# Two layers written out, with the next layer's conditioning made early, parameters loaded in two parts and expert weights in 8 KB rows

### Which function is being tuned?

```python
def trunk_layer(x, cond, p, cache):
    ada = jax.nn.silu(cond) @ p['ada_w'] + p['ada_b']            # does not depend on x
    sh_m, sc_m, g_m, sh_f, sc_f, g_f = jnp.split(ada[:, None, :], 6, axis=-1)
    hm = rms_norm(x, p['norm_mix_w']) * (1.0 + sc_m) + sh_m
    m, st = token_mixer(hm, p, cache)      # one input projection, then gated DeltaNet | retention |
    x = x + g_m * m                        # neighbourhood attention | short convolution, one output projection
    hf = rms_norm(x, p['norm_ffn_w']) * (1.0 + sc_f) + sh_f
    x = x + g_f * hier_moe(hf, p)          # 32 experts, 1 group of 4, 2 of its 8 experts
    return x, st

# in the gated DeltaNet, per chunk, head and direction:
decay = jnp.exp(jnp.where(causal, gc[..., :, None] - gc[..., None, :], -jnp.inf))
low = jnp.where(strict, jnp.einsum('nbhcd,nbhed->nbhce', k * bt[..., None], k) * decay, 0.0)
t_inv = lax.linalg.triangular_solve(eye + low, ..., left_side=True, lower=True)
u = t_inv @ (v * bt[..., None])
attn = jnp.einsum('nbhcd,nbhed->nbhce', q, k) * decay
```

### Which lines change?

- The loops over the layers and over the quads' loads are written out.
- Three conditioning slots of layer 1 are loaded and multiplied in layer 0, ahead of, between and behind its mixers' work (`ada_next`); layer 1 begins without any conditioning slot.
- Constants and parameters come in two parts each. Layer 1's parameters are issued in layer 0's expert stage, behind quad 0.
- At the end of a layer the residual, the squares and the sum of squares go by pairs of feature tiles; the output goes out by pairs.
- A quad comes in three pieces (gate, up, down) of 8 KB rows; the last down piece in two halves.
- The DeltaNet's decay takes the running sum as a per-partition column on VectorE in place of a second matmul and a mask of -1e30 (`gneg` and `after` leave); beta is a per-partition column in place of a matmul; GpSimd masks `attn` behind levels 2 and 3; beta of the values is applied where the result is copied out.

The diff, cut to its core:

```diff
+LOADS = (
+    ((ADA, 0, 0, 0), (ADA, 0, 1, 1), (ADA, 0, 2, 2), (TOKW, 0, 0, 3), (FEAT, 0, 0, 0), (FEAT, 0, 1, 1), (FEAT, 0, 2, 2), (FEAT, 0, 3, 3),
+     (ADA, 0, 3, 0), (ADA, 0, 4, 1), (ADA, 1, 0, 2), (ADA, 1, 1, 3), (ADA, 1, 2, 0), (ADA, 0, 5, 1), (ADA, 0, 6, 2), (ADA, 0, 7, 3),
+     (OUT, 0, 0, 1), (OUT, 0, 1, 2), (OUT, 0, 2, 3)),
+    ((TOKW, 1, 0, 0), (FEAT, 1, 0, 1), (FEAT, 1, 1, 2), (FEAT, 1, 2, 3), (FEAT, 1, 3, 0), (ADA, 1, 3, 1), (ADA, 1, 4, 2), (ADA, 1, 5, 3),
+     (ADA, 1, 6, 0), (ADA, 1, 7, 1), (OUT, 1, 0, 1), (OUT, 1, 1, 2), (OUT, 1, 2, 3)),
+)
+ADA_ORDER = ((0, 0), (0, 1), (0, 2), (0, 3), (1, 0), (0, 4), (1, 1), (1, 2), (0, 5), (0, 6), (0, 7), (1, 3), (1, 4), (1, 5), (1, 6), (1, 7))
+ADA_TURN = {piece: n + 1 for n, piece in enumerate(ADA_ORDER)}
+ADA_TOGETHER = (((0, 4), (1, 1), (1, 2)), ((1, 4),))
...
+    ("ident", P), ("zeros", P), ("ones", P), ("blockones", P), ("fold", 2 * ADA_TILES), ("idx", 2), ("prio", PER_GROUP),
+    ("upto_f", P), ("upto_b", P), ("after_f", P), ("after_b", P), ("rot", P), ("cos", P), ("sin", P), ("lag_f", P), ("lag_b", P),
+    ("cross_f", P), ("cross_b", P), ("colmask", GRID_W), ("levels", 2 * LEVELS * P))
...
+CONST_EARLY = CONST["prio"].stop
+PARAM_EARLY = PARAM["nat_bias"].start
+NORM_PARTS = 4
+ADA_NEXT = 3
...
+            def piece_in(i, four, landed):
+                sp.dma_start(piece[i], four[:, :, i * 2048:(i + 1) * 2048].rearrange("e p r -> p e r")).then_inc(slot_in[landed], 16)
+            def down_half_in(kk, four, landed):
+                half = slice(kk * D_MODEL, (kk + 1) * D_MODEL)
+                sp.dma_start(piece[2][:, :, half], four[:, :, 4096:SLOT][:, :, half].rearrange("e p r -> p e r")).then_inc(slot_in[landed], 16)
+            def param_early(l):
+                sp.dma_start(param[:, 0:PARAM_EARLY], src["param"][l][:, 0:PARAM_EARLY]).then_inc(sem["param_dma"], 16)
+            def param_late(l):
+                sp.dma_start(param[:, PARAM_EARLY:PARAM_W], src["param"][l][:, PARAM_EARLY:PARAM_W]).then_inc(sem["param_big"], 16)
...
+                for n, (what, w, part, slot) in enumerate(LOADS[l]):
+                    if holds[slot] is not None:
+                        consumed(*holds[slot])
                     elif l > 0:
-                        last = max(p for p in range(PIECES) if piece_at[p] < (i + 1) * SLOT)
-                        slot_free(l - 1, HEAD_SLOTS + N_EXPERTS - PIECES + last)
-                    ring_in(i, head_slot(l, i))
-                    if l == 0 and i == 0:
+                        sp.wait_ge(sem["piece_mm"], rise(l - 1, "piece_mm", (QUADS - 1) * PIECES + min(((slot + 1) * SLOT - 1) // PIECE_W, PIECES - 1) + 1))
+                    holds[slot] = (what, w, part)
+                    ring_in(what, w, part, slot)
+                    if l == 0 and n == 0:
                         sp.dma_start(xT[:], src["xT"]).then_inc(const_in, 16)
-                        sp.dma_start(const[:], src["const"]).then_inc(const_in, 16)
-                    if i == RING - 1:
-                        if l > 0:
-                            sp.wait_ge(sem["layer_done"], l + 1)
-                        sp.dma_start(param[:], src["param"][l]).then_inc(sem["param_dma"], 16)
-                for i in range(PIECES):
-                    for j in range(piece_at[i] // SLOT, (piece_at[i] + (8192 if i < 2 else 4096) - 1) // SLOT + 1):
-                        slot_free(l, HEAD_SLOTS - RING + j)
-                    piece_in(i, src["moe"][l, 0:QUAD])
-                with sp.Fori(1, QUADS) as turn:
-                    e4 = turn * QUAD
-                    for i in range(PIECES):
-                        sp.wait_ge(sem["piece_mm"], e4 + (l * PER["piece_mm"] + i - PIECES + 1))
-                        piece_in(i, src["moe"][l, bass.ds(e4, QUAD)])
-            sp.wait_ge(sem["layer_done"], DEPTH + 1)
-            sp.dma_start(dst["yT"], xT[:]).then_inc(y_out, 16)
-            sp.wait_ge(y_out, 16)
+                        sp.dma_start(const[:, 0:CONST_EARLY], src["const"][:, 0:CONST_EARLY]).then_inc(const_in, 16)
+                        param_early(0)
+                    if l == 0 and n == 5:
+                        sp.dma_start(const[:, CONST_EARLY:CONST_W], src["const"][:, CONST_EARLY:CONST_W]).then_inc(const_rest, 16)
+                        param_late(0)
+                for q in range(QUADS):
+                    if q == 1 and l + 1 < DEPTH:
+                        sp.wait_ge(sem["route_dve"], rise(l, "route_dve", 1))
+                        param_early(l + 1)
+                        param_late(l + 1)
+                    four = src["moe"][l, q * QUAD:(q + 1) * QUAD]
+                    for i, landed in enumerate((GATE, UP, DOWN)):
+                        if q == 0:
+                            for j in range(i * PIECE_W // SLOT, ((i + 1) * PIECE_W - 1) // SLOT + 1):
+                                consumed(*holds[j])
+                        else:
+                            sp.wait_ge(sem["piece_mm"], rise(l, "piece_mm", PIECES * (q - 1) + i + 1))
+                        if q == QUADS - 1 and landed == DOWN:
+                            down_half_in(0, four, DOWN)
+                            down_half_in(1, four, DOWN_LAST)
+                        else:
+                            piece_in(i, four, landed)
+            for i in range(NORM_PARTS):
+                two = slice(2 * i, 2 * i + 2)
+                sp.wait_ge(sem["x_new"], rise(DEPTH - 1, "x_new", i + 1))
+                sp.dma_start(dst["yT"][:, two, :], xT[:, two, :]).then_inc(y_out, 16)
+            sp.wait_ge(y_out, 16 * NORM_PARTS)
...
-                for i in range(ADA_FIRST):
-                    if i >= 2:
-                        pe.wait_ge(sem["ada_row"], rise(l, "ada_row", i - 1))
-                    ada(i, 6 + i % 2)
-                    if i == 0:
-                        norm_sum(norm, 1, 1, range(KT))
-                    if i > 0:
-                        if i > 1:
-                            pe.wait_ge(sem["ada_dve"], rise(l, "ada_dve", i - 1))
-                        ada_transpose(i - 1, 5)
-                pe.wait_ge(sem["ada_dve"], rise(l, "ada_dve", ADA_FIRST - 1))
-                ada_transpose(ADA_FIRST - 1, 5)
-                keep_busy(7, 2)
+                if l == 0:
+                    for i in range(ADA_FIRST):
+                        if i >= 2:
+                            pe.wait_ge(sem["ada_row"], ADA_TURN[l, i - 2])
+                        ada(l, i, 6 + i % 2)
+                        if i == 0:
+                            for part in range(NORM_PARTS):
+                                norm_sum(norm1, part + 1, 4, range(2 * part, 2 * part + 2))
+                        if i > 0:
+                            if i > 1:
+                                pe.wait_ge(sem["ada_dve"], ADA_TURN[l, i - 2])
+                            ada_transpose(l, i - 1, 5)
+                    pe.wait_ge(sem["ada_dve"], ADA_TURN[l, ADA_FIRST - 2])
+                    ada_transpose(l, ADA_FIRST - 1, 5)
+                    keep_busy(7, 2)
+                else:
+                    for part in range(NORM_PARTS):
+                        norm_sum(norm1, part + 1, 4, range(2 * part, 2 * part + 2))
+                    keep_busy(7, 6)
...
-                ada(ADA_FIRST, 7)
-                ada_transpose(ADA_FIRST, 6)
-                keep_busy(5, 3)
+                ada(l, ADA_FIRST, 7)
+                if l == 0:
+                    ada(1, 0, 5)
+                ada_transpose(l, ADA_FIRST, 6)
+                if l > 0:
+                    keep_busy(5, 3)
...
-                ada(ADA_FIRST + 1, 3)
-                keep_busy(4, 8)
+                for n, (w, i) in enumerate(ADA_TOGETHER[l]):
+                    ada(w, i, 3, column=n * P)
+                keep_busy(4, 2 if l == 0 else 8)
...
+                        mm(ps[:, 6, d * 4:d * 4 + 4], upto[d], gdec[:, s, d * 4:d * 4 + 4], start=True, stop=True)
+                        last = mm(ps[:, 6, 8 + d * 4:12 + d * 4], after[d], gdec[:, s, d * 4:d * 4 + 4], start=True, stop=True)
+                    last.then_inc(sem["gcol_mm"], 1)
...
-                            mm(ps[:, 2 + d, h * P:(h + 1) * P], bc(gcol, P), upto[d], start=True, stop=False)
-                            last = mm(ps[:, 2 + d, h * P:(h + 1) * P], upto[d], bc(gneg[:, s, d * 4 + h:d * 4 + h + 1], P),
-                                      start=False, stop=True)
+                            last = mm(ps[:, 2 + d, h * P:(h + 1) * P], bc(gcol, P), upto[d], start=True, stop=True)
...
-                            bcol = beta[:, s, d * 4 + h:d * 4 + h + 1]
-                            last = mm(ps[:, 4 + d, h * P:(h + 1) * P], bc(bcol, P), ident, start=True, stop=True)
-                    last.then_inc(sem["gr_mm"], 1)
...
-                        piece_here(q, i)
-                        for k in range(4):
+                    for w, landed in enumerate((GATE, UP)):
+                        piece_here(q, landed)
```

(156 more changed lines are left out.)

240 lines of the change are left out of this document (125 added, 115 removed).

### What did one profiled run look like?

The page is one execution under the profiler, slowest core; times in us unless marked ns, Lnnn a source line. Parts: engine busy times, 40 slices in busy tenths (PEclk is TensorE's granted clock), DMA queues, the critical chain, the costliest instruction groups (busy, mean ns, idle before and its releaser), DMA issues.

```text
span 1144.1 us, 19500 instructions
## 1 busy us (share of the span) xinstructions
PE 924.7 (81%) x8436; PEld 647.5 (57%) x8436; DVE 342.2 (30%) x633; ACT 214.5 (19%) x374; POOL 96.9 (8%) x101
## 2 busy tenths in 40 slices
PE   3689999999999767766667899989899976667774
PEld 3469956778775333323254898668778533333331
DVE  0236464645142000000012565545541500000002
ACT  1314451212121000000013244412120300000000
POOL 0000021404001000000000001122320100000000
PEclk8789999999999899888898899999999988999888
DMA  9943470110296999999997346411005599999996
GB/s 386 427 193 139 193 304 6 40 42 3 80 361 256 409 409 409 409 409 409 416 424 327 146 186 234 181 42 39 6 3 226 218 405 409 409 409 409 409 409 260
DMA packets 56660, 298.98 MB, mean 261 GB/s; under 512 B 2432, under 2 KB 2432, under 8 KB 51840
## 3 DMA queue, kind: packets, MB, share of 16 engines
q1 hardware_dynamic: 56160, 296.67, 64.8%
q0 software_dynamic: 416, 1.05, 0.3%
HBM read 295.61 MB, written 2.10 MB: 260 GB/s over the span
## 4 chain that ended last, share of the span: by engine, by line
PE 47%; DMA 34%; DVE 6%; issue 6%; ACT 3%; SPq 2%; POOL 1%; DVEq 0%; POOLq 0%; ACTq 0%
DMA ring_all<-in_moe 28%; PE ps L836 7%; DMA param<-in_param 6%; PE ps L771 5%; PE ps L521 4%; PE ps L522 4%; PE ps L523 4%; PE ps L621 4%; PE ps L497 2%; PE ps L721 2%; PE ps L474 1%; POOL arena L1668 1%; PE ps L814 1%; PE ps L448 1%; SPq L388 1%
## 5 line engine op out<-in xcount | busy, mean ns | idle before, releaser
L836 PE MATMUL ps<-ring_all,arena 128*32 128x512 f32 x1024 | 151.4, 746 | 106.5 <-DMA ring_all<-in_moe 105.0
L836 PEld LDWEIGHTS ps<-ring_all,arena 128*32 128x32 f32 x1024 | 35.7, 134 | 213.6 <-DMA ring_all<-in_moe 122.5
L521 PE MATMUL ps<-arena_r 128*128 128x256 f32 x384 | 110.2, 287 | 10.4 <-DVE ring_r L1249 10.4
L523 PE MATMUL ps<-arena_r,ring_r 128*128 128x256 f32 x384 | 109.4, 285 | 0.0
L522 PE MATMUL ps<-hT_r,arena_r 128*128 128x256 f32 x384 | 109.0, 284 | 0.0
L1577 DVE TENSOR_TENSOR arena<-ps,arena 128x256 f32<-128x256 f32 x16 | 6.8, 424 | 305.2 <-ACT arena L1157 305.2
L521 PEld LDWEIGHTS ps<-arena_r 128*128 128x128 f32 x384 | 74.1, 193 | 10.6 <-DVE ring_r L1249 10.6
L523 PEld LDWEIGHTS ps<-arena_r,ring_r 128*128 128x128 f32 x384 | 74.0, 193 | 0.0
L522 PEld LDWEIGHTS ps<-hT_r,arena_r 128*128 128x128 f32 x384 | 73.9, 193 | 0.0
L448 PE MATMUL ps<-ring,condp 128*32 128x128 f32 x1536 | 55.1, 292 | 22.2 <-DMA ring<-in_ada_w 14.2
L1249 DVE TENSOR_TENSOR ring_r<-ring,arena_r 128x2048 fp32r<-128x2048 f32 x24 | 54.8, 2291 | 57.4 <-ACT arena_r L1006 57.2
(11 more groups left out here) (278 smaller groups left out, 1145.3 us busy)
## 6 DMA issues: line engine op xcount, KB each, us to landing
ring_all<-in_moe SPq DMA_DIRECT2D x96, 2048.0 KB, 22.1
ring<-in_ada_w SPq DMA_DIRECT2D x16, 3072.0 KB, 11.4
ring<-in_w_feat SPq DMA_DIRECT2D x8, 3072.0 KB, 24.7
ring<-in_w_tok SPq DMA_DIRECT2D x2, 2112.0 KB, 30.9
ring<-in_w_out SPq DMA_DIRECT2D x2, 2048.0 KB, 7.4
ring<-in_w_out SPq DMA_DIRECT2D x4, 1024.0 KB, 4.7
param<-in_param SPq DMA_DIRECT2D x2, 1501.5 KB, 31.8
const<-in_const SPq DMA_DIRECT2D x1, 1899.0 KB, 16.2
```

What stands on the lines that cost most here:

```text
L521: mm(out, hi, ph_hi[:, k, :], start=k == 0, stop=False)
L523: last = mm(out, low[:, k, tile], ph_hi[:, k, :], start=False, stop=k == KT - 1)
L836: last = mm(ps[rows, 4, :].rearrange("p (w n) -> p w n", w=2), xg[:, q % 2, 4 * i + k, rows], up_gate(i, e, k), start=i + k == 0, stop=i = ...
```

### How fast was the old version?

| | before |
|---|---|
| time, median of 3 runs | 1145.76 us (1144.72 to 1146.36) |
| profiled execution: its time / its span | 1146.13 us / 1144.1 us |
| TensorE busy, share of the span | 924.7 us, 81% |
| VectorE / ScalarE / GpSimd busy | 342.2 / 214.5 / 96.9 us |
| bytes moved, mean rate | 298.98 MB, 261 GB/s |
| chain that ended last: transfers of expert weights / of parameters | 28% / 6% of the span |
| chain that ended last: TensorE / transfers | 47% / 34% of the span |

### What was predicted before the run?

It took TensorE's queue waits at both starts, the transfer-bound expert stage and a DeltaNet stretch as what matters. 13 + 25 - 4 - 2 + 9 + 12 + 2 = 55 us gained gave 1091 us, range 1077 to 1111 us.

### What happened to the run time?

New time over old: 0.9443, so faster.

The changed kernel takes 1081.84 us (median of 4 runs, 1080.44 to 1083.43) against 1145.94 us of the kernel before, a ratio of 0.9443 with a 95% interval of 0.9426 to 0.9459. That is 64.1 us less. The profiled execution's span is 1079.8 us, 64.3 us less than before.

The account below looks back on a forecast made before the run.

Parts of the forecast that it names:

- Boundary: Start of layer 1: projection no longer waits for conditioning weights or parameters, about 8 us stay, 25 us gained.
- Start: Start of layer 0: last conditioning slot lands near 30 us, projection begins at 39 us instead of 51.74, 13 us gained.
- Parameters in the expert stream: Layer 0's expert stage: the parameters take 1.5 MB of its stream at 409 GB/s, 4 us given back.
- Conditioning in layer 0: Layer 0: the moved conditioning mostly replaces filler matmuls where the queue is nearly empty, 2 us put against it.
- 8 KB rows: Expert stages: fixed cost per row puts 8 KB rows near 418 GB/s, about 4.5 us a layer, 9 us for two.
- The rival that had the queue run dry at each refill: Expert quads: three large pieces cost 4 us for each of 14 quads, eating the 55 us; slower given 0.03.
- DeltaNet: Last vector result to GpSimd's first mask: matmuls and a chained product leave, 3 us for each of four stretches, 12 us.
- Output by pairs: Output of the kernel: sending it by pairs gives 2 us.

### Why was the prediction right, and where its terms were off?

The forecast was 1091 us, a gain of 55 us; 64 us were measured. **The main cause** of the outcome is that two waits of TensorE for the weight queue are gone, together 37 of the 64 us. At the boundary between the layers three conditioning slots (9.4 MB), one slot of the input projection (2.2 MB) and, behind them, 1.5 MB of parameters came in, and the projection waited for the conditioning and the parameters: 38.8 us from the last scatter to layer 1's projection became 12.9 us, 25.9 us gained. At the start of the kernel 51.74 us became 40.39 us, 11.4 us gained; this wait was not put back by itself, and the figure is read from the two chains of waits. Next come the DeltaNet with 20.4 us and the expert stream with 9.3 us.

- *Boundary, 25 us forecast:* 25.9 us, right, and as one term. About 8 us were to stay between the last residual and layer 1's projection, and 7.5 us did. With the parameters alone put back the kernel took 1099.6 us, with the conditioning alone 1098.9 us, 17.8 and 17.1 us slower than 1081.84 us. Either one restores two thirds of the wait, so neither move alone would have brought more than about 9 us (25.9 - 17.1 or 25.9 - 17.8). The forecast had the parameters behind the three conditioning slots; the slot of the input projection was ahead of them too.
- *Start, 13 us forecast:* 11.4 us. The third conditioning slot landed at 31.2 us, not 30 us, and its matmuls, transposes and modulation follow it one by one. The Trainium skill (DMA: Bandwidth & Descriptors, Specifications) names 435 GB/s as the ceiling of the fabric. The traces agree, with 433 GB/s between 4 and 28 us before the change and 428 GB/s after it, so a faster queue could have brought little here.
- *Parameters in the expert stream, 4 us given back in the forecast:* this step failed, they cost nothing measurable. It charged their 1.5 MB at the stage's 409 GB/s, as if the queue were busy all through the stage. They were issued at 322.2 us, when the ring was full and the queue idle (4 GB/s between 320 and 330 us with the parameters put back to layer 1). Layer 0's expert stage takes 220.1 us with them, 219.9 us without.
- *Conditioning in layer 0, 2 us given back:* also nearly nothing. With it in layer 0 the stretch from projection to output projection took 232.5 us, with filler in its place 233.8 us.
- *8 KB rows, 9 us forecast:* the two expert stages gained 9.3 us. The rate went to 421 GB/s, over the estimate of 418. That estimate took 425 GB/s for rows of 24 KB, but the window behind it also held 3.7 MB in shorter rows (the slot of the input projection and the parameters). With 4 KB rows put back, and all else as changed, the stages took 225.9 and 226.0 us in place of 220.1 and 219.9 us, 6 us a layer. In that trace they are also 1.2 and 1.4 us longer than before the change, which would put a small cost on the rest of the rearrangement (three large pieces in place of four, half-wide matmuls); this is not shown, as the medians of the two kernels differ by 8.4 us and not by 12 us. The rival that had the queue run dry at each refill didn't come: the DMA share stayed at 1.01. The Trainium skill (DMA: Bandwidth & Descriptors, Specifications) puts the smallest transfer for line rate at 512 B; the rows here are longer, and the rate still rose by 3% from 4 KB to 8 KB, so for this stream the measurement decides.
- *DeltaNet, 12 us forecast:* the largest miss, 20.4 us, with the right mechanism and a size too small. Matmuls and a chained product were to leave the stretch between the last vector result and GpSimd's first mask, 3 us for each of four chunks; the first chunk gave 5.3 us from the vector result to the first products of the inverse. (The 11.6 us that the forecast read for the stretch begin at the start of the last vector instruction; from its end they are 10.9 us.) With sixteen matmuls a chunk put back, whose results nothing reads, the kernel took 1097.03 us, 15.2 us slower, but in layer 1 partly by a lower granted clock (0.95 in place of 0.98). In layer 0, at a clock of 1.00, 7.1 of the 10.1 us gained there went: about 70% of the gain is TensorE's own time. In the kernel before, ScalarE's exponentials also stood 3.7 us behind late column matmuls. Moving these ahead, alone in the kernel before, took 1150.54 us against 1145.63 us: TensorE's first matmuls behind GpSimd's mask began 0.8 us earlier, and then the granted clock was 0.50 for 6 us, where it had been 1.00. So this order was not most of the gain; what it adds at an equal clock is open. What makes up the rest, about 6 us in both layers, was not isolated; VectorE's shorter chain is a guess.
- *Not forecast:* 2.6 us lost between output projection and experts. The router's stretch ran at a granted clock of 0.74 (312 to 325 us) in place of 0.86 (332 to 344 us before), and its transposes and filler became the end of the path there, where VectorE's routing had been. The clock was at its lower level (0.50, 1.2 GHz) from 314 to 320 us. Why it fell was not tried.
- *Output by pairs, 2 us forecast:* 1.1 us from the last scatter to the end.

### What carries over to other kernels?

A chain of waits names the transfer that landed last, and behind it can stand another that landed just before: price what is left when the named one is gone, and move both or expect little. Prefetched bytes cost nothing here in a stretch where the ring was full and waited for its first use; look for such a stretch before charging them at the rate of the steady stream. Where TensorE's order of work is the path, count every matmul in it before looking at the waits of the other engines. The fillers in that path (1.5 us in the first chunk of the DeltaNet) were not taken out in any run, so what they cost there is not shown.

### What did the runs show of the hardware?

- The rate of one queue went with the row: 409 GB/s with 4 KB and 421 GB/s with 8 KB rows, at a DMA share of 1.03 and 1.01. Twice as many transfers of half the size, with 8 KB rows, kept 421 GB/s. A window of transfers with rows of 12 to 24 KB (conditioning, one slot of the input projection, parameters) moved 425 GB/s at a share of 1.00.
- The granted clock of the same work differed from kernel to kernel and from layer to layer. With the column matmuls moved ahead it was 0.50 (1.2 GHz) from 206 to 212 us, where the kernel before had 1.00; with the sixteen matmuls put back, layer 1's DeltaNet took 110.7 us at 0.95 and layer 0's 105.9 us at 1.00. What made it fall is not shown.
- Runs of one kernel can lie some 5 us apart (1145.33 and 1150.58 us for the kernel with the moved columns). One profiled execution with 4 KB rows, 9 us over its median, took 105.2 us for layer 1's DeltaNet at a granted clock of 0.94; the changed kernel took 100.3 us at 0.98.
